# A gain table of the first norm built by TensorE from a 4 KB row, and the first GLU units in another order

**Trace summary.** One profiled execution on the slowest core, in us unless ns is written; L12 is line 12 of the kernel. 1 busy time (PEld: TensorE's weight loads), 2 busy tenths in 40 slices (PEclk: granted clock), 3 DMA queues, 4 the chain that ended last, 5 costly groups with the idle time before them and its releaser, 6 DMA issues.

```text
span 899.8 us, 13332 instructions; the slowest of 8 cores (895.4 to 899.8 us)
## 1 busy us (share of the span) xinstructions
PE 858.9 (95%) x4936; PEld 437.0 (49%) x4936; DVE 390.4 (43%) x500; ACT 306.8 (34%) x552; POOL 127.3 (14%) x293
## 2 busy tenths in 40 slices
PE   1899999999999999999799999999999999999997
PEld 1657444465764455554344444444444444444443
DVE  1477758347457678876331123231232222212122
ACT  2332446432546667764231111331012320111101
POOL 3121113121113224221310000000000000000000
PEclk9999999999999999999899999999999999999999
DMA  9599058359893456977793014010121101210011
GB/s 192 151 172 193 1 187 273 122 98 159 162 232 58 71 164 170 199 148 187 176 203 67 1 70 141 24 47 1 71 92 73 47 1 47 78 64 0 1 47 70
DMA packets 25312, 95.85 MB, mean 107 GB/s; under 512 B 2944, under 2 KB 3072, under 8 KB 24480
## 3 DMA queue, kind: packets, MB, share of 16 engines
q0 software_dynamic: 7776, 33.03, 23.3%
q1 hardware_dynamic: 17472, 61.97, 20.1%
HBM read 107.05 MB, written 20.97 MB: 142 GB/s over the span
## 4 chain that ended last, share of the span: by engine, by line
PE 91%; ACT 3%; DMA 2%; DVE 1%; issue 1%; POOL 1%; DVEq 0%; SPq 0%; POOLq 0%; ACTq 0%
PE pp L374 87%; PE pp L433 4%; ACT t L354 3%; DMA t<-x 2%; DVE t L367 1%; DVE t L1003 1%; POOL t L377 0%; POOL t L1124 0%; SPq L377 0%; DVE t L357 0%; ACT L354 0%; DVEq L1189 0%; POOL t L357 0%; DVE t L371 0%; POOLq L1189 0%
## 5 line engine op out<-in xcount | busy, mean ns | idle before, releaser
L374 PE MATMUL pp<-t,t 128*128 128x512 bf16 (+2 forms) x4272 | 827.7, 355 | 3.8 <-ACT t L354 2.7
L374 PEld LDWEIGHTS pp<-t,t 128*128 128x128 bf16 x4272 | 397.1, 98 | 410.6 <-issue 9.1
L357 DVE TENSOR_TENSOR t<-pp,t 128x512 bf16<-128x512 f32 (+4 forms) x173 | 150.4, 873 | 370.2 <-PE pp L374 199.3
L354 ACT ACTIVATE t<-pp 128x512 f32<-128x512 f32 (+5 forms) x216 | 161.6, 760 | 359.2 <-PE pp L374 323.4
L367 DVE SCALAR_TENSOR_TENSOR t<-t,t,t 128x1024 bf16<-128x1024 f32 (+4 forms) x100 | 126.6, 1271 | 58.2 <-POOL t L357 36.9
L361 POOL TENSOR_SCALAR t<-t 128x1 f32<-128x1 f32 (+2 forms) x102 | 24.6, 241 | 634.2 <-ACT t L354 329.4
L433 PE MATMUL pp<-t,t 128*128 128x128 bf16 (+1 forms) x664 | 48.5, 223 | 30.3 <-DVE t L367 27.1
L354 ACT ACTIVATE pp<-pp 128x1024 f32<-128x1024 f32 (+1 forms) x17 | 16.3, 958 | 142.3 <-PE pp L374 142.3
L433 PEld LDWEIGHTS pp<-t,t 128*128 128x128 bf16 (+1 forms) x664 | 42.3, 100 | 44.9 <-issue 34.6
L357 POOL TENSOR_TENSOR t<-t,t 128x1 f32<-128x1 f32 (+2 forms) x103 | 60.6, 589 | 15.3 <-POOL t L361 0.2
L354 ACT ACTIVATE t<-pp,t 128x256 bf16<-128x256 f32 (+2 forms) x76 | 44.0, 584 | 42.8 <-DVE t L1003 34.2
(11 more groups left out here) (27 smaller groups left out, 60.9 us busy)
## 6 DMA issues: line engine op xcount, KB each, us to landing
t<-x SPq DMA_DIRECT2D x68, 512.0 KB, 6.9
x<-t SPq DMA_DIRECT2D x24, 512.0 KB, 3.8
t<-w_gu POOLq DMA_DIRECT2D x22, 512.0 KB, 7.3
out<-t SPq DMA_DIRECT2D x15, 512.0 KB, 2.8
t<-w_dn POOLq DMA_DIRECT2D x6, 768.0 KB, 17.2
t<-gains SPq DMA_DIRECT2D x6, 512.0 KB, 10.5
t<-w_ing POOLq DMA_DIRECT2D x8, 256.0 KB, 17.9
t<-w_inc POOLq DMA_DIRECT2D x4, 512.0 KB, 10.1
```

What stands on the lines that cost most here:

```text
L354: S.op("act", lambda e: e.activation(out=out, in_=in_, func=func, **kw), reads, writes)
L357: S.op(eng, lambda e: e.tensor_tensor(out=out, in0=in0, in1=in1, op=op), reads, writes)
L374: S.op("pe", lambda e: e.matmul(out, lhsT=lhsT, rhs=rhs, start=start, stop=stop), reads, writes, signal)
```

**Timings so far.**

| | us |
|---|---|
| time, median of 3 runs | 901.28 |
| lowest and highest of the 3 runs | 900.07, 927.17 |
| the profiled execution's own time | 901.29 |
| its span on the slowest core | 899.8 |
| spans of the 8 cores | 895.4 to 899.8 |
| TensorE (PE) matmuls busy | 858.9 (95%) |
| DVE busy | 390.4 (43%) |
| ScalarE (ACT) busy | 306.8 (34%) |
| GpSimd (POOL) busy | 127.3 (14%) |
| share of the chain that ended last: PE | 91% |
| share of that chain: DMA | 2% |

**Reference program.**

```python
def rmsnorm(x, g):
    xf = x.astype(jnp.float32)
    y = xf * lax.rsqrt(jnp.mean(xf * xf, axis=-1, keepdims=True) + RMS_EPS)
    return (y * g.astype(jnp.float32)).astype(x.dtype)

def parallel_conv_mixer(h, ...):
    u = jnp.einsum("bsd,dc->bsc", h, w_mix_in.astype(h.dtype))  # (B, S, D_IN_ALL)
    b_a, c_a, v_a, glu_v, glu_g = jnp.split(u, [...], axis=-1)
    y_a = b_a * causal_dwconv(c_a * v_a, conv_a_w)
    z = glu_v * jax.nn.sigmoid(glu_g)
    z = causal_dwconv(z, conv_b_w) + conv_b_b.astype(z.dtype)
    y_b = jax.nn.silu(layernorm(z, ln_b_g, ln_b_b))
    y = jnp.concatenate([y_a, y_b], axis=-1)
    return jnp.einsum("bsc,cd->bsd", y, w_mix_out.astype(y.dtype))

def reference(...):
    mem_n = rmsnorm(mem, mem_norm_g)
    x = x + rmsnorm(parallel_conv_mixer(rmsnorm(x, mix_pre_g), ...), mix_post_g)
    x = x + rmsnorm(memory_cross_attention(rmsnorm(x, xa_pre_g), mem_n, ...), xa_post_g)
    x = x + rmsnorm(swiglu_ffn(rmsnorm(x, ffn_pre_g), ...), ffn_post_g)
```

**Patch.** The full G0 load is taken out of its place before the loads of x. Instead the gain comes as eight rows of 128 values (4 KB). DVE splits it into three bf16 parts that add up to the float32 value, and makes a selection matrix for each row; TensorE multiplies them in 24 matmuls of 128 columns, which leave the table in a pair of PSUM banks. Block 0 is normed with the table in PSUM, and DVE then copies it to G0 for the others. The units and transposes of the first six blocks stand in another order on TensorE: a unit of block 0 before the transposes of block 1, transposes of a block between the units of a group, and the next block's norm ahead of the eviction of the group.

```diff
--- before.py
+++ after.py
@@ -209,6 +209,7 @@
     wsm_d = dr("wsm", [128, NG * ND * P])
     gain_d = dr("gains", [6, 128, D])
     cb_d = dr("cb", [128, 512])
+    grow_d = dr("g_row", [8, 128])
     id_d = dr("ident", [128, 128])
     wing_d = dr("w_ing", [128, 4, 8, 256])
     winc_d = dr("w_inc", [128, 4, 8, 256])
@@ -307,6 +308,9 @@
         Bm = buf([128, 8, D], BF16, U0 + 16384, ["B%d" % i for i in range(8)])
         ev = buf([128, 3, 512], F32, U0 + 34816, ["ev0", "ev1", "ev2"])
         cb = buf([128, 512], F32, U0 + 40960, ["cb"])
+        grow = buf([8, 2, 128], F32, U0 + 36864, ["grow0", "grow1"])
+        gpc = buf([8, 3, 128], BF16, U0 + 37888, ["gpc0", "gpc1", "gpc2"])
+        gsel = buf([8, 8, 128], BF16, U0 + 38912, ["gsel"])
         h3 = [gbuf([128, 8, FT], BF16, U0 + 34816, ["g0_%d" % b for b in range(4)], "h30"),
               gbuf([128, 8, FT], BF16, U0, ["g1_%d" % b for b in range(4)], "h31")]
         actb = buf([128, NJ, FT], BF16, U0 + 8192, ["a%d" % j for j in range(NJ)])
@@ -423,7 +427,8 @@
             if g is None:
                 ts("dve", hs, xap, r, None, MUL, None, [xkey, "st%d" % i], ["hs%d" % s])
             else:
-                stt(hs, xap, r, g[0:n, :], MUL, MUL, [xkey, "st%d" % i, gkey], ["hs%d" % s])
+                stt(hs, xap, r, g[0:n, :], MUL, MUL, [xkey, "st%d" % i] + (gkey if isinstance(gkey, list) else [gkey]),
+                    ["hs%d" % s])
             return s
 
         def prep(xap, xkey, g, gkey, n=128):
@@ -467,6 +472,22 @@
                 if store is not None:
                     pend.append(store)
             return one, two, three
+
+        def gain_rows():
+            for p in range(3):
+                cp("dve", gpc[:, p, :], grow[:, p % 2, :], ["grow%d" % (p % 2)], ["gpc%d" % p])
+                if p < 2:
+                    tt("dve", grow[:, 1 - p, :], grow[:, p, :], gpc[:, p, :], SUB, ["grow%d" % p, "gpc%d" % p],
+                       ["grow%d" % (1 - p)])
+
+        def gain_bcast():
+            cp("dve", gsel[:, :, :], ident[0:8, 0:8].unsqueeze(2).broadcast_to([8, 8, 128]), ["ident"], ["gsel"])
+            pt, bk = pair()
+            for kc in range(8):
+                for p in range(3):
+                    mm(pt[:, kc * 128:(kc + 1) * 128], gsel[:, kc, :], gpc[:, p, :], p == 0, p == 2,
+                       ["gsel", "gpc%d" % p], [bk[kc // 4]], p == 2 and kc % 4 == 3)
+            return pt, bk
 
         def wload(sem, out, in_, writes, reads=()):
             dma("pool", sem, out, in_, list(reads), writes)
@@ -477,13 +498,14 @@
         xset[0] = [0, 1, 2, 3, 4, 9, 12, 13]
         xs0 = {0: load_x(x_d[0])}
         idf = ev[:, 0, 0:128]
+        dma("sp", "grow", grow[:, 0, :], grow_d, [], ["grow0"])
         dma("sp", "ident", idf, id_d, [], ["ev0"])
-        dma("sp", "G0", G0[:], gain_d[GN_MIXPRE], [], ["G0"])
         for b in range(1, 8):
             xs0[b] = load_x(x_d[b], ["x%d" % xs0[b - 2]] if b >= 3 else [])
         dma("sp", "sm", sm[:], small_d, ["wg6"], ["sm"])
         dma("sp", "xh", tm0[0:HALO, :], xh_d, [], ["tm0"])
         dma("sp", "wsm", wsm[:], wsm_d, [], ["wsm"])
+        gain_rows()
         cp("dve", ident[:], idf, ["ev0"], ["ident"])
 
         evc = [0]
@@ -526,9 +548,11 @@
         def glu_ev(b, pt, bk):
             glu_evict(pt, bk, [(0, 4, zst[:, :, b, :], "zs%d" % b)], 4)()
 
-        def glu_part(units):
+        def glu_part(units, hooks={}, pre_ev=None):
             pt, bk = pair()
             for u, (b, c) in enumerate(units):
+                if u in hooks:
+                    hooks[u]()
                 for kc in range(8):
                     mm(pt[:, u * 256:(u + 1) * 256], hT[:, kc, b * 128:(b + 1) * 128], wing[:, c, kc, :], kc == 0, kc == 7,
                        ["h%d" % b, "wg%d" % (2 * c + kc // 4)], [bk[u // 2]], kc == 7)
@@ -539,6 +563,8 @@
                     runs[-1][4] = c + 1
                 else:
                     runs.append([u, u + 1, b, c, c + 1])
+            if pre_ev is not None:
+                pre_ev()
             glu_evict(pt, bk, [(u0, u1, zst[:, c0 * 8:c1 * 8, b, :], "zs%d" % b) for u0, u1, b, c0, c1 in runs],
                       len(units))()
 
@@ -738,38 +764,34 @@
         def q2(b):
             hp[b] = px2(pt1[b], xs0[b])
 
+        def tq(b, eng):
+            return lambda: t_x(b, hp[b], eng)
+
         q1(0)
-        q2(0)
+        gpt, gbk = gain_bcast()
+        hp[0] = prep2(pt1[0], xt[xs0[0]], "x%d" % xs0[0], gpt, gbk)
         t_x(0, hp[0], "dve")
+        cp("dve", G0[:, :], gpt[:, :], gbk, ["G0"])
         q1(1)
         q2(1)
-        t_x(1, hp[1], "dve")
         q1(2)
-        glu_part([(0, 0), (1, 0)])
-        q2(2)
-        t_x(2, hp[2], "dve")
+        glu_part([(0, 0)], pre_ev=lambda: (t_x(1, hp[1], "dve"), q2(2)))
         q1(3)
-        q2(3)
-        glu_part([(0, 1), (1, 1), (2, 0), (2, 1)])
+        glu_part([(1, 0), (0, 1), (1, 1)], {1: tq(2, "dve")}, lambda: q2(3))
         q1(4)
-        t_x(3, hp[3], "dve")
-        q2(4)
-        glu_part([(0, 2), (1, 2), (3, 0), (3, 1)])
+        glu_part([(2, 0), (2, 1), (0, 2), (1, 2)], {2: tq(3, "dve")}, lambda: q2(4))
         q1(5)
-        t_x(4, hp[4], "act")
-        q2(5)
-        glu_part([(2, 2), (3, 2), (4, 0), (4, 1)])
+        glu_part([(2, 2), (3, 0), (3, 1), (3, 2)], {1: tq(4, "act")}, lambda: q2(5))
         q1(6)
-        t_x(5, hp[5], "act")
-        q2(6)
+        glu_part([(4, 0), (4, 1), (4, 2)], {2: tq(5, "act")}, lambda: q2(6))
         wload_c(0)
         glu_part([(0, 3), (1, 3), (2, 3), (3, 3)])
         q1(7)
         q2(7)
         wload_c(1)
-        glu_part([(4, 2), (4, 3), (5, 0), (5, 1)])
         t_x(6, hp[6], "act")
         hx = prep(tm0[0:HALO, :], "tm0", G0, "G0", HALO)
+        glu_part([(4, 3), (5, 0), (5, 1)])
         glu_part([(5, 2), (5, 3)])
         t_x(7, hp[7], "act")
         wload_c(2)
@@ -1235,7 +1257,7 @@
     shared = {
         "mem": f(mem).reshape(2, 128, D), "small": small, "wsm": wsm, "gains": c_(gains), "w_ing": c_(w_ing),
         "w_inc": c_(w_inc), "w_inb": c_(w_inb), "ident": np.eye(128, dtype=np.float32),
-        "cb": c_(np.broadcast_to(f(conv_b_b)[None, :], (128, 512))),
+        "g_row": c_(f(mix_pre_g).reshape(8, 128)), "cb": c_(np.broadcast_to(f(conv_b_b)[None, :], (128, 512))),
         "w_out": kmaj(w_mix_out), "w_k": kmaj(w_k), "w_v": kmaj(w_v), "w_qT": kmaj(f(w_q).T), "w_o": kmaj(w_o),
         "w_gu": w_gu, "w_dn": kmaj(w_down),
     }
```

**After the run.** The kernel needs nearly the same time, 0.43% less.

The changed kernel takes 897.88 us in the median of 11 runs. Its ratio to the kernel before is 0.9957, with a 95% interval from 0.9943 to 0.9971: it is 0.4% faster, or 3.9 us of 901.28. In the profiled executions the slowest core's span went from 899.8 to 894.5 us, and the mean of the eight spans from 897.35 to 892.83 us.

The account below looks back on a forecast made before the run. The prediction took TensorE to be bound at the start by what it is fed and busy all the time from 40 us. Its terms, 2.5 + 1.5 = 4 us off 901.3, gave 897.3 us, range 894.5 to 900.8 us.

Parts of the forecast that it names:

- The change removes 512 KB in front of block 1, so all lands 2 to 3 us earlier: Loads at the start: without 512 KB of gains, 2.8 us at 188 GB/s, block 1 and all later blocks land 2 to 3 us earlier.
- the forecast saving: Start of the kernel: block 1 and the blocks behind it land 2 to 3 us earlier, entered in the sum as 2.5 us.
- The table at about 9.5 us and the first transposes at 11 us, three earlier: Block 0 at the start: gain table at about 9.5 us, TensorE's first transposes at 11 us instead of 14.03 us.
- 3.0 forecast: TensorE at the start: the table's 24 matmuls of 128 columns, at 126 ns, take 3.0 us, mostly in idle time.
- With unit (0, 0) ahead of block 1's transposes, and the next norm ahead of an eviction, some 1.5 us: TensorE between 15 and 40 us: the two reorderings remove some of its idle time, some 1.5 us.
- What the start saves should reach the end in full: Whole kernel: TensorE is busy all the time from 40 us on, so time saved at the start shortens the total in full.
- 2.5 + 1.5: The forecast gain in us: 2.5 from the start, 1.5 from idle time between 15 and 40 us; sum 4 us of 901.3.
- its main term: The 2.5 us in the sum, for block 1 and later blocks landing 2 to 3 us earlier without the 512 KB.
- The feared slowdown: At the start: transfers collide, the row lands late, table after 13 us, mid-group transposes make TensorE wait; costs 2 us, giving 903.3 us.
- the 3 us: Start of the kernel: 512 KB less ahead of block 1, so it and later blocks land 2 to 3 us earlier.

**Why the total came out right and the reasons for it did not.**

**The main cause.** The 4 us come from one place in the order of the work, not from the load that was removed. In the kernel before, DVE's norm of block 2 stood behind the eviction of the first two GLU units, which can only start when their matmuls have ended. So TensorE waited 2.42 us for a norm whose inputs had been there for 2.8 us (root at 20.26 us, norm at 23.10 us on core 5), and on seven of the eight cores the matmuls behind the wait ran at the 1.2 GHz level for a time. Moving that one norm ahead of the eviction, in the kernel before and with nothing else, gave a ratio of 0.9963 (0.9938 to 0.9988, two executions), and the halo's transposes, the first work behind the reordered stretch (the halo mark below), started at a mean of 49.34 us in place of 53.11 us; the whole change has 0.9957 and 48.75 us. The new order without the table gave 0.9953 (0.9935 to 0.9971), the table without the new order 1.0001 (0.9989 to 1.0014).

**"The change removes 512 KB in front of block 1, so all lands 2 to 3 us earlier", counted as 2.5 us: this is the step that failed.** Block 1 did land 2.0 us earlier (ScalarE's squares of it start at 12.54 us in place of 14.54 us, means of eight cores). In the mean of the cores none of it reached TensorE: block 1's transposes start at 18.60 us, 0.3 us later than before. What stood ahead of block 1 on DVE was the table's own chain: on core 2 block 1's root was ready at 14.36 us, and its norm started at 17.47 us, behind the norm of block 0, the copy of its transposes and the copy of the table. I took an early landing for an early start, and did not lay out DVE's order behind it.

The mean hides two kinds of cores, and the metric is the slowest core. In the profiled execution of the whole change the identity landed 3.3 and 3.9 us after its issue on cores 0 and 4, and there block 1's transposes started at 16.6 us and the halo's at 47.7 and 46.5 us. On the six others it took 6.9 to 7.6 us, and the two starts were at 18.9 to 19.7 us and at 48.2 to 49.7 us. TensorE on core 0:

```profile
12.15 1.01 PE L438 MATMUL pp<-t,t 128*128 128x128 bf16 x8 [1.60 <-DVE t L371]
...
16.63 1.01 PE L438 MATMUL pp<-t,t 128*128 128x128 bf16 x8 [0.51 <-DVE t L371]
```

With the table built from the row but the units in the old order, cores 0, 2, 4 and 6 took 2.0 us less than before and the others 1.1 us more (means of 11 executions against 7), and the time stayed. So part of the forecast saving is there, on the cores where the table is early, and the others keep it out of the time.

**"The table at about 9.5 us and the first transposes at 11 us, three earlier": wrong by 3 us.** I took the identity's arrival from the kernel before (DVE used it at a mean of 5.49 us). Issued 0.42 us later, behind the small row, it came to DVE at 8.94 us on the slowest core, and the 24 matmuls started at a mean of 9.81 us. Their own cost was close: 2.71 us against 3.0 forecast. On the slowest core the table stood in PSUM at 12.8 us, no earlier than the full load had landed on the slowest core before (12.60 us), and the first transposes came at a mean of 14.13 us against 13.03 us.

**"With unit (0, 0) ahead of block 1's transposes, and the next norm ahead of an eviction, some 1.5 us": the right place, mis-sized, and half of it wrong.** Of the two, only the norm counts. With unit (0, 0), the first GLU unit, put back behind block 1's transposes and the rest of the change kept, the ratio was 0.9948 (0.9928 to 0.9968), no worse than the whole change. From block 1's transposes to the halo mark the change gave 4.6 us, not 1.5 us: TensorE's waits fell by 2.1 us (3.03 to 0.96), the unit's 1.9 us went ahead of block 1's transposes, and the rest of the work took 0.7 us less. With the unit put back, the same stretch gave 5.1 us: all 3.0 us of waits, and 2.1 us in which the same matmuls took less time (31.76 to 29.69). So I sized the waits too low, and left out that TensorE can work more slowly behind a wait. That part could be read from the kernel before: a transposes group took 1.01 us early on and 0.61 us later.

**"What the start saves should reach the end in full": about true.** The halo mark moved by 4.4 us and the mean span by 4.5 us. The total came out by luck: a loss of 0.3 us up to block 1 and a gain of 4.6 us behind it happened to give nearly the same sum as 2.5 + 1.5, and the forecast total of 4 us met a measured 3.9 us without its main term.

**The feared slowdown** (late table, transposes in the middle of a group) was half there: the table was late, because of the identity and not of the row (which DVE had at 4.48 us on the slowest core), and cost 1.1 us at block 0, but 0.3 us at block 1 and nothing that the time shows, and the transposes inside the groups caused no long wait.

**The clock.** On core 5 before, the engine was idle but for 0.11 us between 22.0 and 24.5 us. The eight transposes right behind this still took 0.61 us, and the granted clock was then 0.71, 0.50 and 0.86 in the stretches that follow; 0.50 is 1.2 GHz of 2.4. With the norm moved the wait was gone and the column read 1.00. The page "TensorE: Matmul & The Clock Gate" of the Trainium skill, section "Part 1: The HAM clock gate (the "warmup" mystery)", says that "the default state is throttled, and activity releases the throttle", and these rows agree: the clock fell after the idle stretch and came back while the engine was full. Not every wait of this length does it, for on core 7 before the same wait of 2.42 us was followed by 32 matmuls in 3.66 us.

**What stays open.** With the row and the identity issued first, the table was ready at 8.4 us, but block 0 was late (10.11 us in place of 5.03 us); with block 0 normed without the gain, its transposes started 3.9 us earlier and those of block 1 only 0.2 us, because block 1's norm still stood behind the table. Whether a table that is early for both, on all cores, would bring the 3 us to the time is not shown, nor why the identity lands early on some cores and late on others. Nor was another order on DVE tried: on core 2 it stood idle for 1.26 us, up to 15.54 us, waiting for block 0's transposes, while the table lay ready behind them; I estimate from the rows that copying the table first would start block 1's norm about 1.1 us earlier (the two copies took 1.82 us, the one of the transposes alone 0.69 us). Nor do the intervals separate the one moved norm (0.9963) from the full new order (0.9953 and 0.9948); at the halo mark the full order is 0.3 to 1.1 us ahead, and which of its other moves does that was not tried.

**What to carry to other kernels.**

When TensorE waits for a vector operation, look at what stands ahead of it on that engine before looking at its data: an operation whose inputs were ready 2 us ago, queued behind one that waits for TensorE itself, is a loop that one moved line opens. A wait of TensorE near the start of a kernel can cost up to about twice its length, since the matmuls behind it may run at the lower clock: with the one norm moved, 1.7 us of waits and 1.8 us of slower matmuls went in the mean of the cores, but on one core of the kernel before, the same wait slowed nothing. And before a transfer is removed, follow the block behind it through every engine to the bottleneck; here 2.0 us of earlier landing ended in front of a busy DVE. Look at all cores and not only at the mean: a change that helps four and hurts four leaves the time of the slowest where it was.

**What the runs showed of the hardware.**

In these kernels the order in which loads are issued at the very start did more to their landing than their size. Block 0 (512 KB) issued at 1.07 us was there at 5.03 us; issued at 1.94 us, behind 68 KB and after GpSimd had begun to issue the weights at 1.55 us, it was there at 10.11 us (means of eight cores). The identity (64 KB) took 3.6 to 4.4 us to land when issued at 1.51 us behind block 0; issued at 1.93 us, behind block 0 and the row, it took 3.3 and 3.9 us on two cores and 6.9 to 7.6 us on six; issued at 1.52 us behind the row alone, it took 1.8 to 2.2 us. The section "Queues, rings and completion order" of the Trainium skill's page "DMA: Bandwidth & Descriptors" says that each DMA engine takes turns between the queues it has work for. That fits loads that must share with the weights' queue once these are under way, but no run here held the weights back, so the cause is not shown.

The column of the granted clock read 1.00 also where matmuls of 256 columns took 226 ns (3.62 us for 16, from 20.06 us on core 0 of the kernel before), against 119 ns (1.91 us for 16) later. So in these traces the duration of the matmuls tells the clock at the start, and the column does so only from its first change on.
